# Constant products on TensorE between the router's steps of a one-core mixer and expert kernel

### Which function is being tuned?

```python
x = x + (y @ w_out[l]).astype(x.dtype)
xt = rmsnorm(x, norm_ffn[l]).reshape(-1, d)          # 256 tokens x 2048
g_logits = (xt @ wg_r).astype(jnp.float32) + bg_r    # 4 groups
g_idx = jnp.argmax(g_logits, axis=-1)
e_logits = ((xt @ we_r).astype(jnp.float32) + be_r).reshape(-1, N_GROUPS, EXPERTS_PER_GROUP)
e_sel = jnp.take_along_axis(e_logits, g_idx[:, None, None], axis=1)[:, 0]
top_p, top_i = lax.top_k(jax.nn.softmax(e_sel, axis=-1), TOP_K_IN_GROUP)
...
for e in range(N_EXPERTS):
    h = jax.nn.silu(xt @ w_gate[e]) * (xt @ w_up[e])
    out = out + combine[:, e:e + 1] * (h @ w_down[e]).astype(jnp.float32)
```

### What was edited?

A helper multiplies the identity by 256 columns of the constants into bank 0, which nobody uses at that time; the results are not read. It is called before the transposes of the last block (3 products), between their two halves (1), after them (2), after the last logits (14), and after the ranks (3).

```diff
             transpose_out(NCH - 1)
             granules(2)
 
+            def keep_clock(k):
+
+                for _ in range(k):
+                    MM(bank[0][:, 0:U], ident, const[:, P:P + U], start=True, stop=True)
+
             def rows_transpose(nb):
 
                 if nb == 0:
@@
                 else:
                     pe.wait_ge(s["txa_ev"], nb)
                     pe.wait_ge(s["txb_ev"], nb)
+                if nb == 3:
+                    pe.wait_ge(s["wo_ev"], 6)
+                    keep_clock(3)
                 for m in range(NM):
+                    if nb == 3 and m == 1:
+                        keep_clock(1)
                     pe.wait_ge(s["wo_ev"], 2 * nb + m + 1)
@@
             rows_transpose(3)
+            keep_clock(2)
             logits(3)
 
+            keep_clock(14)
             pe.wait_ge(s["goh_done"], 1)
             R = bank[1]
@@
                 down(1, 0)
                 down(1, 1)
 
+            keep_clock(3)
             pe.wait_ge(s["keys_done"], 1)
             pe.wait_ge(s["sel_done"], 1)
```

### What does the profiler show before the change?

The page is one execution under the profiler, slowest core; times in us unless marked ns, Lnnn a source line. Parts: engine busy times, 40 slices in busy tenths (PEclk is TensorE's granted clock), DMA queues, the critical chain, the costliest instruction groups (busy, mean ns, idle before and its releaser), DMA issues.

```text
span 1047.9 us, 18125 instructions
## 1 busy us (share of the span) xinstructions
PE 969.8 (93%) x8033; PEld 747.7 (71%) x8033; DVE 458.3 (44%) x696; ACT 270.5 (26%) x434; POOL 73.4 (7%) x81
## 2 busy tenths in 40 slices
PE   1899898999998998999997999999999999999983
PEld 1899898888997998988886765656565656565641
DVE  5647965443356556655444114132322323241405
ACT  1546332222234555535541001000101000000103
POOL 5020001114001000150000000000000000000000
PEclk9899989999999999999997999999999999999988
DMA  9476533122333344378977699999999999999972
GB/s 302 112 226 207 161 121 122 61 86 73 109 121 121 121 127 156 121 218 337 350 276 328 265 428 427 428 426 425 428 427 427 428 427 426 429 427 429 427 337 82
DMA packets 79650, 286.84 MB, mean 274 GB/s; under 512 B 3612, under 2 KB 54888, under 8 KB 66768
## 3 DMA queue, kind: packets, MB, share of 16 engines
q1 hardware_dynamic: 77456, 279.98, 68.3%
q0 software_dynamic: 1824, 4.04, 1.6%
q10 hardware_dynamic: 288, 1.61, 0.4%
HBM read 281.40 MB, written 4.22 MB: 273 GB/s over the span
## 4 chain that ended last, share of the span: by engine, by line
PE 51%; DMA 4%; DVE 2%; POOL 1%; ACT 1%; issue 1%; DVEq 0%; SPq 0%; ACTq 0%; POOLq 0%
PE bank L1242 19%; PE bank L1261 11%; PE bank L1220 6%; DMA arena<-in_expert_w_down 4%; PE bank L884 3%; PE bank L885 3%; PE bank L886 3%; PE bank L1224 2%; PE bank L817 1%; PE bank L1225 1%; PE bank L867 1%; PE bank L1178 1%; DVE arena L1798 1%; POOL arena L500 0%; DVE arena L1877 0%
## 5 line engine op out<-in xcount | busy, mean ns | idle before, releaser
L867 PE MATMUL bank<-xTr,hi 128*128 128x256 f32 x1344 | 253.1, 289 | 4.4 <-DVE ring_r L1402 4.4
L1242 PE MATMUL bank<-arena 128*64 128x256 f32 x2048 | 232.0, 381 | 0.7 <-DMA arena<-in_expert_w_up 0.7
L1402 DVE TENSOR_TENSOR ring_r<-arena,hi 128x1024 fp32r<-128x1024 f32 x132 | 162.6, 1241 | 158.5 <-ACT hi L566 156.6
L867 PEld LDWEIGHTS bank<-xTr,hi 128*128 128x128 f32 x1344 | 215.4, 196 | 9.0 <-DVE ring_r L1402 5.4
L1242 PEld LDWEIGHTS bank<-arena 128*64 128x64 f32 x2048 | 146.0, 137 | 80.0 <-issue 15.4
L867 PE MATMUL bank<-xTr,ring_r 128*128 128x256 f32 x672 | 192.5, 286 | 0.0
L566 ACT ACTIVATE hi<-arena 128x1024 fp32r<-128x1024 f32 x132 | 138.3, 1058 | 114.7 <-PE bank L867 88.6
L867 PEld LDWEIGHTS bank<-xTr,ring_r 128*128 128x128 f32 x672 | 131.3, 195 | 0.0
L1261 PE MATMUL bank<-arena,const 128*64 128x512 f32 x512 | 117.7, 608 | 3.9 <-DMA arena<-in_expert_w_down 3.5
L1798 DVE TENSOR_TENSOR arena<-arena,bank 128x512 f32<-128x512 f32 x64 | 67.7, 1104 | 40.9 <-PE bank L1225 40.9
L1261 PEld LDWEIGHTS bank<-arena,const 128*64 128x64 f32 x512 | 35.6, 139 | 68.9 <-issue 65.7
(11 more groups left out here) (300 smaller groups left out, 962.3 us busy)
## 6 DMA issues: line engine op xcount, KB each, us to landing
arena<-in_expert_w_gate SPq DMA_DIRECT2D x32, 2048.0 KB, 24.3
arena<-in_expert_w_up SPq DMA_DIRECT2D x32, 2048.0 KB, 23.3
arena<-in_expert_w_down SPq DMA_DIRECT2D x32, 2048.0 KB, 24.4
arena<-in_w_in SPq DMA_DIRECT2D x50, 1024.0 KB, 5.1
arena<-in_w_out SPq DMA_DIRECT2D x16, 1024.0 KB, 6.2
arena<-in_x SPq DMA_DIRECT2D x2, 1024.0 KB, 10.5
arena<-in_x SPq DMA_DIRECT2D x4, 512.0 KB, 7.3
x_scratch<-arena SPq DMA_DIRECT2D x4, 512.0 KB, 7.6
```

What stands on the lines that cost most here:

```text
L867: ins = MM(PJ[n % 2][:, h * U:(h + 1) * U], a, b, start=False, stop=h == 1 and q == 3 and tt == 3 and k == 2)
L1242: ins = MM(bank[2 + st_][CAP * a:CAP * a + CAP, c // 2 * U:(c // 2 + 1) * U], xg[:, t, CAP * a:CAP * a + CAP], slot(b + a)[:, t * U:(t + 1 ...
L1402: TT(ring_r[:, n % 2, q, :], ring[:, n % 2, q, :], hi[:, g % NHI, :].bitcast(f32), ALU.subtract).then_inc(s["lo_done"], 1)
```

### What were the times without the change?

| what | value |
|---|---|
| device time, median of 3 runs | 1048.67 us (1048.48 to 1048.82) |
| the profiled execution's own time | 1049.7 us |
| span of the profiled execution | 1047.9 us |
| mean granted TensorE clock | 0.974 |
| TensorE busy | 969.8 us (93%) |
| VectorE busy | 458.3 us (44%) |
| bytes read from HBM | 281.40 MB, 273 GB/s over the span |

### What was expected?

The prediction took a chain through VectorE and TensorE to bound the kernel at the router. The gather's 2.6 us less about 0.4 us gave 2.2 us; it expected 1046.4 us, 8 times in 10 between 1045.6 and 1048.1 us.

### Faster or slower?

New time over old: 0.9964, so close to no change.

Timed beside the kernel before, the changed kernel takes 0.9964 of its time, 95% interval 0.9949 to 0.998. On the 1048.67 us of before that is 1044.9 us, a gain of 3.8 us (2.1 to 5.3). Its 20 executions run from 1041.16 to 1050.68 us (median 1046.5), 20 of the kernel before from 1045.77 to 1054.39 us (median 1049.13); the medians lie 2.6 us apart, and the spread is no narrower than before (9.5 and 8.6 us). The profiled execution took 1046.67 us, with a span of 1044.9 us and a mean granted clock of 0.984 (0.974 before).

A forecast was written before the change was run, and what follows sets the result against it.

The forecast's parts named there:

- the mechanism at the router: At the router: added products keep the clock at 1.00, so the gather and with it the weight stream start earlier or finish sooner.
- The clock would be kept over the wait: In TensorE's 5.99 us wait for the choice of experts: clock stays at 1.00, where it was 0.50 after that wait.
- Gather 2.6 us shorter: The 64 gather instructions behind the ranks: 7.5 us at clock 1.00 where they took 10.14 us, a gain of 2.6 us.
- The price of the added products, about 0.4 us: Around the router: products before the transposes start its chain some 0.4 us later; the fourteen cost 0 to 0.6 us.
- An earlier gather starts the weight stream earlier, and the end moves with it: From gather to kernel end: what TensorE gains at the router is kept, as the DMA queues stand idle until then.
- the 2.2 us of one profile: Whole sum at the router: 2.6 us from the gather less about 0.4 us for added products is 2.2 us.
- that transfer wait: Near the kernel's end: the chain runs through a weight transfer of 37.22 us.
- The named danger: In the wait for the choice of experts: clock falls while the fourteen products run, gather gains nothing, about 1054 us.

### Why the prediction missed

The prediction was 1046.4 us with a range of 1045.6 to 1048.1 us; the measured ratio puts the time at 1044.9 us. The direction and the mechanism at the router held; the size did not, and the range was too narrow. The forecast gain of 2.3 us still lies within the measured 2.1 to 5.3 us, near its lower end, so how much it was short by is itself uncertain.

**Main cause of the gain.** The constant products keep TensorE's clock at 1.00 (2.4 GHz) over the wait for the choice of experts. In the kernel before, TensorE idles 5.99 us there, the clock falls to 0.50 (1.2 GHz), and the ranks (the count of each token's place in its group) and most of the gather run at half speed. The first expert product then starts 22.9 to 25.5 us after the last projection product (five profiles of kernels with the old router, mean 23.9), and with the change after 21.9 us (four profiles). Without the fourteen products in the wait, and all else of the change left, the clock fell again, the stage took 25.84 us, and the kernel took 1.0002 of the time before (0.9968 to 1.0035).

**The clock would be kept over the wait: right.** It stood at 1.00 from 562 to 580 us in all four profiles with the change. The Trainium skill, TensorE: Matmul & The Clock Gate, section "What's actually happening", says that the clock is gated by how busy the array has been of late; the trace agrees, with 0.50 where TensorE had idled and 1.00 where it had been given products.

**Gather 2.6 us shorter: right, 2.83 us.** From its start to the next transposes it took 9.97 us (571.38 to 581.35) and takes 7.14 us (572.96 to 580.10).

**The price of the added products, about 0.4 us: nearly, 0.58 us.** The products ahead of the transposes put these 0.26 us later and the logits 0.40 us later, counted from the last projection product. The fourteen cost nothing beyond that: they end where the ranks start, at 570.44 us, right behind the operation that chooses the experts (570.20 + 0.19 us). The three behind the ranks take 1.38 us (571.58 to 572.96), where the selection matrix was done at 572.04. That makes 2.83 - 0.58 = 2.25 us, against 2.2 forecast, and 2.24 measured between the first profiles of the two kernels.

**The step that failed: "An earlier gather starts the weight stream earlier, and the end moves with it", taken as one for one, with the 2.2 us of one profile as the whole sum.** Whatever might differ behind the router stood at nothing in that sum, without a reason. That the end follows is shown: with 28 products in the wait instead of 14, the first expert product started 5.9 us later and the output store 7.0 us later. But the end gained more than the stage: 2.99 us for 1.99 in the means of the profiles (five with the old router, four with the new), and 4.02 us for 2.24 between the first profile of the kernel before and that of the changed one. In that pair the rest is:

- 0.97 us, because the kernel before lost the clock once more near its end, in a wait of 3.47 us for the last weights, and its first down products took 9.82 us instead of 7.09. The prediction read that transfer wait, but not the clock behind it. This is no steady part of the gain: two other profiles of the kernel before show waits of 3.52 and 3.73 us there with the clock at 1.00, and with constant products in those waits of both kernels the gain did not shrink (0.9938 against 0.9987, or 5.1 us).
- 0.77 us in the landing of the last weights. From the first refill of a weight slot to the second down products, the last that wait for weights, it takes 428.4 to 428.5 us in the four profiles with the new router, and 429.1 to 429.4 us in the four with the old one that didn't lose the clock near the end. TensorE's pace between isn't the reason: in all eleven profiles the last refills are issued 381.74 to 381.76 us after the first, so the difference arises while the last transfers land. Nor is it shown to be the change's doing: with 28 products in the wait the clock stood at 1.00 at the router too, and it took 429.58 us. Why isn't shown.

**The stage was taken as a constant.** That 2.2 us came so close to the 2.24 us measured there is in part luck, as the 24.16 us of the first profile are one draw: the stage took from 22.90 to 25.50 us in profiles of the old router, so the change is worth 1.0 to 3.6 us there, execution by execution, 2.0 in the mean of these five. In the longest of them the clock had fallen before the logits, which then took 1.9 us each half instead of 1.1.

**The range was drawn from three times within 0.34 us.** Twenty executions of the same kernel spread over 8.6 us; of 31 more, whose clocks are known, the longest (1051.8 to 1053.9 us) had a mean granted clock of 0.969 to 0.971, the others (1045.1 to 1051.2 us) 0.974 to 0.981. The router is not the whole of that: the changed kernel spreads as widely (1041.16 to 1050.68 us), though its router stage took 21.91 to 21.92 us in four profiles of executions from 1044.43 to 1046.67 us. Far ahead of the router, where the kernels are the same, one wait alone goes with more than 2 us: the last projection product starts at 558.6 us in the mean of the five profiles that lost the clock there, and at 556.0 us in that of the six others. A range that fits the sum of one profile can't hold that.

**The named danger did not come about.** The clock falling among the fourteen products, with a time of 1054 us, was seen in none of these four profiles.

**What stays open.** To the output store, the mean gain in the profiles is 482.14 - 479.15 = 2.99 us; the timed runs say 3.8 us (2.1 to 5.3), and 3.7 us in a second timing (1.0 to 6.2). The profiles' 3 us lie within both. Where both kernels had constant products ahead of the first down products, and where both had them in both waits near the end, their timed means lay 4.7 and 5.1 us apart, but their profiles only 1.7 and 1.9 us to the store. Whether the kernel before's executions above 1051 us, of which there is no profile, lose still more at the router, or elsewhere, is not known.

### What carries over to other kernels?

Where TensorE waits several microseconds for a chain of small operations and then works on the critical path, constant products into a free bank can buy back the clock behind the wait: 14 products of 0.44 us in a wait of 6 us saved 2.8 us of a 10 us gather. Size them to end when the wait ends, since what goes beyond it is paid in full at the end (with 14 more the output store came 7 us later). The three behind the ranks outlasted their wait by 0.9 us; the kernel without them wasn't run. Before a forecast is made of such a change, more than one profile is wanted, because the stretch at half clock differs between executions of one kernel, and stages that the change doesn't touch differ too.

### What did the hardware show beyond that?

- The same wait does and doesn't lose the clock. Ahead of the first down products of the last four experts a wait of 3.47 us lost it, waits of 3.52 and 3.73 us in other executions of the same program didn't, and in the kernel with 28 products a wait of 2.66 us was followed by 0.50 just after it ended, while the changed kernel kept 1.00 behind one of the same length. Some 30 us after the start, where the kernels of all eleven profiles are the same, TensorE idles for about 3 us: the five executions with 2.99 to 3.04 us lost the clock there (a first product of 0.76 to 0.77 us behind it), the six with 3.09 to 3.24 us kept it (0.47 us). The Trainium skill says in the section named above that the monitor's window runs freely and isn't reset by the start of a kernel; these rows agree with that. What is read from one trace as a wait that is short enough is not a bound.
- The clock also fell without a long idle stretch: in another profile of the kernel before, TensorE was busy for 1.13 and 1.21 us of two stretches of 2 us (556 to 560 us, with waits of 0.87 and 0.79 us), the clock fell at the end of the second, and it was then 0.50 through logits, wait, ranks and most of the gather.
- A constant product of 128 x 256 `f32` columns takes 0.44 us at clock 1.00 (28 instructions from 564.29 to 570.44 us: 0.22 us each, two for a product).
